# Issue order and piece size of the down-projection loads in a mixture-of-experts trunk

### Which function is being tuned?

```python
def hier_moe(hn, w_group, b_group, w_router, b_router, w_gate_e, w_up_e, w_down_e):
    ...
    for g in range(MOE_GROUPS):
        hid = (jax.nn.silu(jnp.einsum('nd,edf->nef', t, w_gate_e[g]))
               * jnp.einsum('nd,edf->nef', t, w_up_e[g]))
        hid = hid * combine[:, g, :, None].astype(hid.dtype)
        out = out + jnp.einsum('nef,efd->nd', hid, w_down_e[g]).astype(F32)
```

### What does the change do?

In the second, the third and the first block of the looped passes, a down load no longer takes half of the rows of four experts in pieces of 4 KB per partition, but all the rows of two experts in pieces of 8 KB. The transposes and the down matmuls of these blocks follow the new layout: each half of the down matmuls now covers two experts with both halves of their rows, instead of four experts with one half. In the issue order, the third pass's first down load (`xs`, which the second pass does not use) is issued right after the opening pass's loads, and the second pass's two down loads of block 1 (`qq`, `ga`) are issued ahead of that block's gate and up loads instead of behind them.

```diff
+        def pair_rows(rows):
+            return rows.rearrange("p (j k) n -> p j (k n)", k=2)
...
-            def down(l, u, g, b, i):
-
-                if i == 0:
+            def down_pair(l, g, b, i):
+
+                e = b * BE + 2 * i
+                return w_down[l, g, e:e + 2].rearrange("j (p k) n -> p j (k n)", p=P)
+
+            def down(l, u, g, b, i, unused_since=None, pairs=True):
+
+                if unused_since is not None:
+                    sp.wait_ge(dn_s, unused_since * NB + (b + 1))
+                elif i == 0:
                     sp.wait_ge(dn_s, u * NB + (b + 1))
                 else:
                     sp.wait_ge(ds_s, u * (2 * NB) + (2 * b + 2))
                 settle(sp)
-                src = w_down[l, g, b * BE:(b + 1) * BE].rearrange("j (k p) n -> p k j n", p=P)
-                sp.dma_start(drows[2 * b + i][:, :, :], src[:, i]).then_inc(d_in_sem[2 * b + i], 16)
+                if pairs:
+                    dst, src = pair_rows(drows[2 * b + i]), down_pair(l, g, b, i)
+                else:
+                    dst = drows[2 * b + i][:, :, :]
+                    src = w_down[l, g, b * BE:(b + 1) * BE].rearrange("j (k p) n -> p k j n", p=P)[:, i]
+                sp.dma_start(dst, src).then_inc(d_in_sem[2 * b + i], 16)
...
-            def experts(l, u, g, down_ahead=(), opening=False):
+            def experts(l, u, g, down_ahead=(), opening=False, rows_first=False, looped=False):
 
                 for b in range(NB):
+                    if rows_first and b == 1:
+                        for i in range(2):
+                            down(l, u, g, b, i)
...
                     for i in range(2):
-                        if (b, i) not in down_ahead:
-                            down(l, u, g, b, i)
+                        if (b, i) not in down_ahead and not (rows_first and b == 1):
+                            down(l, u, g, b, i, pairs=not (opening or looped and b))
...
                 down(l, before + 1, 1, 0, 1)
-                for i in range(1, PLAIN):
-                    experts(l, before + i, i, down_ahead=[(0, 0), (0, 1)] if i == 1 else [])
+                down(l, before + 2, 2, 0, 0, unused_since=before + 1)
+                experts(l, before + 1, 1, down_ahead=[(0, 0), (0, 1)], rows_first=True)
+                experts(l, before + 2, 2, down_ahead=[(0, 0)])
...
+                    pairs_in = not (opened or looped and b)
                     for k in range(2):
-                        ins = nc.tensor.transpose(bank[3][:, k * P:(k + 1) * P], hid[:, b, k * P:(k + 1) * P], ident)
+                        part = hid[:, b, :].rearrange("p (q k) -> p k q", k=2)[:, k] if pairs_in else hid[:, b, k * P:(k + 1) * P]
+                        ins = nc.tensor.transpose(bank[3][:, k * P:(k + 1) * P], part, ident)
...
                         for n in range(2):
-                            for j in range(BE):
+                            steps = ([(2 * k + a, j, 2 * a + j) for j in range(2) for a in range(2)] if pairs_in
+                                     else [(j, k, j) for j in range(BE)])
+                            for j, half, row in steps:
                                 ins = nc.tensor.matmul(bank[4 + n][j * S:(j + 1) * S, :],
-                                                       hidT[:, b, k * P + j * S:k * P + (j + 1) * S],
-                                                       rows[:, j, n * NCOL:(n + 1) * NCOL], start=k == 0, stop=k == 1)
+                                                       hidT[:, b, half * P + j * S:half * P + (j + 1) * S],
+                                                       rows[:, row, n * NCOL:(n + 1) * NCOL], start=half == 0, stop=half == 1)
```

More of the change, by code:

```diff
@@ L700, in experts @@
                                 sp.dma_start(up_part[i][:, js, :], src[:, js, :]).then_inc(got, 16)
-                            down(l, u, g, 1, 0)
+                            down(l, u, g, 1, 0, pairs=False)
                             filled(sp, l, JOB[(("router", 1), 0)])
@@ L742, in _ @@
                         settle(sp)
-                        src = w_down[l, 1, 0:BE].rearrange("j (k p) n -> p k j n", p=P)
-                        sp.dma_start(mix_rows, src[:, 0]).then_inc(mix_in, 16)
+                        sp.dma_start(pair_rows(mix_rows), down_pair(l, 1, 0, 0)).then_inc(mix_in, 16)
                         drained(sp, l, JOB[(GATES[3], 4)])
@@ L755, in _ @@
                 settle(sp)
-                down(l, before, 0, 0, 0)
+                down(l, before, 0, 0, 0, pairs=False)
                 up(l, before, 0, 0, 0)
@@ L761, in _ @@
                 settle(sp)
-                down(l, before, 0, 0, 1)
-                down(l, before, 0, 1, 1)
+                down(l, before, 0, 0, 1, pairs=False)
+                down(l, before, 0, 1, 1, pairs=False)
                 experts(l, before, 0, down_ahead=[(0, 0), (0, 1), (1, 0), (1, 1)], opening=True)
                 down(l, before + 1, 1, 0, 1)
-                for i in range(1, PLAIN):
-                    experts(l, before + i, i, down_ahead=[(0, 0), (0, 1)] if i == 1 else [])
+                down(l, before + 2, 2, 0, 0, unused_since=before + 1)
+                experts(l, before + 1, 1, down_ahead=[(0, 0), (0, 1)], rows_first=True)
+                experts(l, before + 2, 2, down_ahead=[(0, 0)])
                 if l == DEPTH - 1:
@@ L774, in _ @@
                 with sp.Fori(PLAIN, total) as i:
-                    experts(l, before + i, group_of(SP, i))
+                    experts(l, before + i, group_of(SP, i), looped=True)
                 before = after
@@ L1219, in gather_both, with expert_pass @@
                         ins.then_inc(gat_s, 1)
-            def expert_pass(u, spared, opened=False, early_rows=False):
+            def expert_pass(u, spared, opened=False, early_rows=False, looped=False):
                 x = xg_ahead if early_rows else xg
@@ L1337, in _ @@
                 with pe.Fori(PLAIN, total) as i:
-                    expert_pass(before + i, l + 1)
+                    expert_pass(before + i, l + 1, looped=True)
                 before = after
```

### What does the profiler show before the change?

The page is one execution under the profiler, slowest core; times in us unless marked ns, Lnnn a source line. Parts: engine busy times, 40 slices in busy tenths (PEclk is TensorE's granted clock), DMA queues, the critical chain, the costliest instruction groups (busy, mean ns, idle before and its releaser), DMA issues.

```text
span 1494.9 us, 23994 instructions
## 1 busy us (share of the span) xinstructions
PE 1376.9 (92%) x9670; PEld 1095.7 (73%) x9670; DVE 842.3 (56%) x1605; ACT 383.5 (26%) x867; POOL 70.1 (5%) x65
## 2 busy tenths in 40 slices
PE   8999999999999999767699999999999999978674
PEld 7888888899999654424288888889999996534241
DVE  5477878796875342112265878787958653322022
ACT  2222567421111111001122235576111021111001
POOL 0000420000000000000000014100000000000000
PEclk9999999999999999989999999999999999998998
DMA  9434443353663789999963455433346646999996
GB/s 318 164 119 178 169 156 113 114 197 114 226 229 111 312 352 390 417 415 417 389 223 124 159 183 173 152 114 127 128 149 214 217 187 266 395 389 415 418 417 245
DMA packets 119102, 358.56 MB, mean 240 GB/s; under 512 B 12112, under 2 KB 14544, under 8 KB 103376
## 3 DMA queue, kind: packets, MB, share of 16 engines
q1 hardware_dynamic: 118448, 354.93, 62.6%
q0 software_dynamic: 544, 2.10, 0.4%
HBM read 355.89 MB, written 1.11 MB: 239 GB/s over the span
## 4 chain that ended last, share of the span: by engine, by line
PE 79%; DMA 16%; DVE 2%; issue 1%; SPq 0%; ACT 0%; DVEq 0%; POOL 0%; POOLq 0%; ACTq 0%
PE bank L920 21%; PE bank L923 18%; PE bank L889 13%; DMA ga<-in_w_down_e 11%; DMA wring<-in_w_up_e 5%; PE bank L870 5%; PE bank L1263 5%; PE bank L1203 4%; PE bank L844 3%; PE bank L1040 2%; PE bank L1323 2%; PE bank L1306 1%; PE bank L1129 1%; PE bank L1116 1%; PE bank L1065 1%
## 5 line engine op out<-in xcount | busy, mean ns | idle before, releaser
L889 PE MATMUL bank<-hT,wring 128*128 128x256 f32 x896 | 196.2, 380 | 0.0
L889 PEld LDWEIGHTS bank<-hT,wring 128*128 128x128 f32 x896 | 169.3, 190 | 23.9 <-issue 0.7
L1263 PE MATMUL bank<-wring,big 128*32 128x256 f32 x1472 | 100.7, 421 | 34.7 <-DMA wring<-in_w_up_e 19.9
L2220 DVE TENSOR_TENSOR h<-bank,h 128x512 f32<-128x512 f32 x64 | 44.3, 692 | 116.7 <-PE bank L1323 116.7
L1263 PEld LDWEIGHTS bank<-wring,big 128*32 128x32 f32 x1472 | 50.2, 121 | 76.0 <-DMA wring<-in_w_up_e 22.1
L1816 DVE SCALAR_TENSOR_TENSOR scr<-bank,prm,scr 128x255 f32<-128x255 f32 (+1 forms) x144 | 62.7, 477 | 46.8 <-ACT scr L1389 44.0
L2211 DVE TENSOR_TENSOR big<-bank,big 128x256 f32<-128x256 f32 x16 | 6.8, 425 | 143.9 <-ACT big L1555 143.9
L920 PE MATMUL bank<-hT,wring 128*128 128x128 f32 x736 | 86.9, 276 | 0.8 <-DVE btok L1673 0.8
L920 PEld LDWEIGHTS bank<-hT,wring 128*128 128x128 f32 x736 | 84.2, 192 | 3.4 <-issue 2.1
L1203 PE MATMUL bank<-big,xn 128*128 128x256 f32 x256 | 72.5, 439 | 12.5 <-DVE big L2127 12.3
L1354 ACT ACTIVATE ga<-bank 128x256 f32<-128x256 f32 x48 | 18.4, 384 | 247.6 <-PE bank L920 173.0
(11 more groups left out here) (370 smaller groups left out, 2333.6 us busy)
## 6 DMA issues: line engine op xcount, KB each, us to landing
wring<-in_w_in SPq DMA_DIRECT2D x68, 1024.0 KB, 7.2
wring<-in_w_gate_e SPq DMA_DIRECT2D x14, 4096.0 KB, 18.1
wring<-in_w_up_e SPq DMA_DIRECT2D x12, 4096.0 KB, 23.6
wring<-in_w_ssd_o SPq DMA_DIRECT2D x16, 1024.0 KB, 6.2
wring<-in_w_ckv SPq DMA_DIRECT2D x16, 1024.0 KB, 7.3
scr<-in_w_down_e SPq DMA_DIRECT2D x8, 2048.0 KB, 22.6
ga<-in_w_down_e SPq DMA_DIRECT2D x8, 2048.0 KB, 29.2
qq<-in_w_down_e SPq DMA_DIRECT2D x8, 2048.0 KB, 24.7
```

What stands on the lines that cost most here:

```text
L889: ins = nc.tensor.matmul(bank[bank_of(job)][:, i * SEQ:(i + 1) * SEQ], wring[:, SLOT[c], k, m:m + P], src[:, k, :], start=n == 0, stop=n = ...
L1263: ins = nc.tensor.matmul(bank[b][j * S:(j + 1) * S, i * F:(i + 1) * F], x[:, k, e:e + S], w[:, k * F:(k + 1) * F], start=k == 0, stop=k == ...
L2220: V.tensor_tensor(hh, bank[6 + n][:, :], hh, ALU.add).then_inc(add_s, 1)
```

### How long did it take before?

| | before |
|---|---|
| median of three runs, us | 1497.14 |
| the profiled execution's time, us | 1496.66 |
| its span in the profile, us | 1494.9 |
| TensorE busy, share of the span | 92% |
| weight bytes and others read, MB | 355.89 |
| mean DMA rate over the span, GB/s | 240 |
| DMA rate in the slices of the expert stages, GB/s | 389 to 418 |
| chain that ended last: TensorE / DMA | 79% / 16% |
| of it DMA into `ga` (down) / into `wring` from `w_up_e` | 11% / 5% |

### Did it help?

Change in run time: +0.66%.

The changed kernel took 1507.02 us (median of four runs, 1505.76 to 1508.11) against 1497.0 us: a ratio of 1.0066, 95% interval 1.0053 to 1.0079. The span of the profiled execution grew from 1494.9 to 1506.2 us. The changed stretch runs from the issue of the opening pass's last down load (`scr`) to the end of the last down matmuls: it took 187.9 us before and 194.1 after in layer 0, and 189.5 and 194.6 in layer 1. The sum of the two differences, 11.4 us, is the whole difference of the spans (11.3 us).

The account below looks back on a forecast made before the run. One DMA queue near 420 GB/s was taken to bound the kernel. A gap of 7 to 11 us less 4.1 us of gains costs 3 to 7 us per layer, 6 to 14 in all: 1508 us, range 1500 to 1515.

Parts of the forecast that it names:

- the new hole: Queue empty before the third pass's second gate load: about 7 us, with regrouping and clock 7 to 11 us per layer.
- the gains: Filled empty stretch plus faster 8 KB pieces, 4.1 us per layer; if only these stay, 1489 us (faster: chance 0.13).
- a stretch ahead of the second pass's second gate load: Queue dry there once per layer, about 2.7 us by the window at 582 us; the early down load fills it.
- the faster pieces: 4 KB down pieces move at 403 to 410 GB/s, 8 KB at 426; 9 loads per layer gain 1.4 us.
- the wait behind that up load: From the second pass's last up load landing to the next gate load: near 32 us; 10 MB queued last 25 us.
- the regrouped down matmuls: In the new order only two experts' down matmuls run side by side instead of four: about 3 us more.
- a lower clock: A clock that drops after longer waits may add one us to the gap between second and third pass.
- The up matmuls: First compute after the second pass's last up load lands, taken as 3.6 us of the near 32 us wait.
- The gather: Between add and selection and the third pass's gate matmuls, taken as 9.5 us of the near 32 us wait.
- landing and issue: Added to the compute steps between second and third pass: about 4 us of the near 32 us wait.

### Why was the prediction right?

Forecast were 1508 us, with a range of 1500 to 1515; measured were 1507.0, against 1497.0 before.

**The main cause.** The DMA queue ran empty between the second and the third pass: in layer 0 the rate fell to 53, 4 and 205 GB/s in the three windows of 4 us from 642 us, 9.5 us of transfer at 422 GB/s. There SyncE waits to issue the third pass's second gate load until TensorE has done up matmuls, down matmuls, scatter, gather and gate matmuls, one after the other; it was issued at 650.39 us where the kernel before issued it at 636.62. This chain starts with the landing of the second pass's last up load, and the queue lives through it on what stands behind that load. Before, this was 16 MB (MB of 2^20 bytes); the two early moves took three down loads out of it, and 10 MB remained. They last 24.8 us at 422 GB/s, and the chain took 31.2 us from the landing to the issue. With the early `xs` load alone (14 MB) the kernel took 1491.05 us, with the early `qq` and `ga` alone (12 MB) 1497.6 us, beside 1496.63 us for the kernel before, and with both 1507.02 us: neither alone costs time that is clear of the noise, what counts is how much is left. When the third pass's `qq` and `ga` were issued early too, the hole at 642 us was filled and one of 8.6 us opened one handover later, with 1507.29 us in all: the early loads borrow time from the next wait.

**The balance.** The forecast put the new hole at 7 to 11 us per layer, and the gains at 4.1: 2.7 for a stretch ahead of the second pass's second gate load in which the queue of the kernel before stood empty, and 1.4 for the faster pieces. (The window at 582 us, which the forecast names for the 2.7 us, has 2.4 of them; the rest is in the window ahead of it, at 383 GB/s.) Measured in layer 0 are 9.5 us, and 1.1 us more in the windows at 622 and 626 us (403 and 322 GB/s), where the up load was issued late because the matmuls before it ran at the lower clock; less 2.7 for the old stretch, which was filled as forecast (422 GB/s in the window at 582 us), and 1.4 for the pieces: 6.5 us. The stretch from the opening pass's last down load to the last down matmuls in fact grew by 6.2 us (layer 1, with a hole of 9.3 us: by 5.2).

**The steps that were mis-sized, and cancelled.** The forecast added up the wait behind that up load: near 32 us, 3 more for the regrouped down matmuls, and perhaps one for a lower clock. Measured were 34.3 us (24.8 of transfers and 9.5 empty), but four terms were off. The up matmuls took 6.56 us instead of 3.6, at a granted clock of 0.52 to 0.63; the kernel before had 5.78 us for the same group, so the forecast's one us for the clock was too little by the trace that it was made from. The gather took 8.02 us instead of 9.5, landing and issue 3.1 us (34.3 less 31.2) instead of about 4, and the regrouping cost 1.7 us instead of 3. In layer 1 the up matmuls, the gather and the down matmuls came to 6.08, 8.05 and 5.38 us. The mechanism was right; that the sum lies so near is in part luck.

**Why the regrouping cost less than forecast.** Each half of the down matmuls now covers two experts instead of four, and the forecast took it that only two can run side by side. A block took 5.38 instead of 3.64 us. That two experts side by side take twice as long as four is true: with the halves apart one took 3.63 us, against 1.92 us with the old grouping. But where both halves' rows are there, the matmuls on `qq` (until 631.23 us) and on `ga` (from 629.36 us) overlap for 1.9 us where one half ends and the next begins. The Trainium skill's page "TensorE: Matmul & The Clock Gate", in the table of "Why this matters for your kernels", says that small matmuls whose outputs lie at different multiples of 32 partitions fall into different column groups of the array and run at the same time. The durations here agree: 16 instructions took 1.92 us over four such groups and 3.63 us over two.

**The regrouping is no cause of the loss, though it lengthens the chain.** The new order with the old pieces and grouping took 1507.81 us, no less than the whole change. The 1.7 us that it saves on the down matmuls were mostly lost in the gather behind them, which took 9.50 us instead of 8.02, with a granted clock of 0.59 at its start.

**The rate of the larger pieces.** The forecast's 1.4 us per layer do not follow from its own figures: 18.9 MB (of 10^6 bytes) at 403 to 410 instead of 426 GB/s are 1.7 to 2.5 us. The new pieces and grouping in the old order took 1494.99 us, 1.6 us less than before for both layers together. Layer 1 gave 1.4 us; in layer 0 of the traced execution the queue lost 0.9 us at the handover to the looped pass, which before the change had no empty moment there. There the chain from the landing of the last up load to the next gate issue had grown from 34.8 to 36.5 us, about what the regrouping adds; that this used up the slack is a reading of one trace, not tested.

**What stays open:** why a clock dip falls on one group of matmuls in one kernel and on another in the next was not tried.

### What carries over to other kernels?

Where one in-order queue is the limit, count at each point at which its issuer waits for compute: bytes in the queue behind the last load that the compute needs, over the rate, against the length of that compute. Moving a load earlier fills the hole ahead of it, but takes the same bytes from the next such point; it is worth most where that point has slack, and the sum of two moves that are harmless alone can overdraw it. A hole in the DMA rate in which TensorE is busy all the time need not mean that the kernel has more TensorE work than before (from 550 to 716 us TensorE was busy for 132.1 us before the change and 131.8 after): look for the wait behind the next issue.

### What did the runs show of the hardware that was not expected?

- Matmuls that read different row buffers and write their outputs at different multiples of 32 partitions overlapped across the border of the two halves of the down matmuls: both together took 5.38 us, where twice 3.63 us had been 7.26.
- With two experts' narrow matmuls side by side, 16 instructions of 128x512 took 3.63 us; with four, 1.92 us.
- The same 64 gate or up matmuls took 3.66 us at a granted clock of 1.00, and, over all seven kernels, 4.9 to 6.6 us where TensorE had waited 3.1 to 6.8 us for a load just before (granted clock down to 0.50 in the windows). A wait for DMA is paid for twice where the next issue hangs on these matmuls: after the change this added 3.0 us to the chain.
